# Token gathering for two expert pairs at once, an unrolled first round, a folded mixing stage and 18 weight slots in a mixing and mixture-of-experts block

## The chip, the cores and the metric

The kernel runs on one core of a Trainium2 chip. The metric is device time in microseconds (us) of one execution: the median of a few executions is compared, and one more execution is recorded by the profiler.

## What is computed

A block over 256 tokens of width 2048, all in float32: a norm, an input projection, a mixing of tokens, an output projection, a hierarchical mixture of experts with two of 16 experts for each token, and a last norm. From the reference:

```python
h = _rmsnorm(x, g_mix)
u = jnp.dot(h, w_in)                                   # 2048 x 2048
p = _multiscale_pool_minus_token(u_pool)               # centred means over 2, 4, 8, 16 tokens
p = jnp.einsum('bsgc,gce->bsge', p, w_pool).reshape(b, s, POOL_WIDTH) * pool_scale
f = _fourier_real(u_four)                              # real part of a 2-D DFT, 4 heads of 256 channels
f = jnp.einsum('bshd,hde->bshe', f, w_fourier).reshape(b, s, FOURIER_WIDTH)
x = x + jnp.dot(jnp.concatenate([p, f], axis=-1), w_out)
h2 = _rmsnorm(x, g_ffn)
# _hier_moe: best of 4 groups, best 2 of its 4 experts, softmax weights (combine)
act = jax.nn.silu(jnp.einsum('nd,edf->nef', hf, w_gate)) * jnp.einsum('nd,edf->nef', hf, w_up) * combine[:, :, None]
x = x + jnp.einsum('nef,efd->nd', act, w_down)         # experts of 2048 x 512, 2048 x 512, 512 x 2048
return _rmsnorm(x, g_final)
```

## The kernel before, in words

There are 256 tokens in two halves `t` of 128 (`TC` = 2), four column blocks of 512 (`NB`) and 16 chunks of 128 channels (`KK`). Semaphores are written out by hand; every engine runs its own program in order, and SyncE (SP) issues nearly all transfers in one queue.

1. **Input projection** (`half_products`, L376 to L390). Weights come as slabs of 1 MB in `slot[0..7]`. ScalarE casts half a slab to the rounded `w_hi` (L656), VectorE makes the rest `w_lo` (L834), and TensorE takes three products of rounded parts (L385 to L387). `u_block` scales the sums into `u` by the norm of each row.
2. **Mixing** (L409 to L456). Five units on TensorE, each of four groups or heads: token transform (L417), window means (L425), channel transform (L435), `w_pool` (L445) and `w_fourier` (L454). ScalarE and VectorE read each unit out; `unit_done`, `unit_act` and `unit_dve` count. The transform of a head over 256 tokens uses 129 cosines and 127 sines; VectorE adds and subtracts mirrored columns (L883 to L886).
3. **Output projection** in the same way as 1, residual added into `xs`, a copy `snap` (over `u`), router logits, top-2 selection, ranks (L930 to L980).
4. **Experts.** The 16 experts are taken as 8 pairs, each expert with at most 64 rows (`CAP`) in a round; the number of rounds is worked out on the chip and is 1 unless an expert has more rows. A pair has 24 slabs: 16 of gate and up (four groups `g`, two of each), 8 of down. For a pair, `pick` is a 0/1 matrix of 256 tokens by 2 x 64 rows. `gather` (L521) multiplies `snap` by `pick`, 4 chunks a time, into `bank[6]` or `bank[7]`, and VectorE scales it into `picked` (L1012). TensorE then runs, in `run_pair` (L576): the selection transposed (L580, L582), gate and up (`gate_up`, L546), one gather for the next pair, `act_rows` transposed (L593), two gathers for the next pair, the down product (`down`, L560) with two `scatter` calls (L572, L573) between its last chunks, the last gather for the next pair, and two more scatters. Between these stand ScalarE's silu (L746), VectorE's product (L1059), ScalarE's copy (L748), ScalarE's cast of a down block (L754), VectorE's rest of it (L1036) and VectorE's add into `xs` (L1045).
5. **Slots.** 16 slots of 1 MB go round: `ORDER` is 8 to 11, 0 to 7, 12 to 15. SP waits for `slot_free[s]` (set by the last product that reads a slab) and then issues the next load into the slot (L329, L332). Before the experts start, slots are filled as the output projection gives them up; 12 to 15 lie over its operands and wait for its end.
6. **Loops.** The experts run in a loop over rounds and, inside, over 4 turns of 2 pairs, on each engine; the engines load the round count ahead of it (L338, L616, L740, L1020).
7. **End.** GpSimd squares and scales the first two column blocks, ScalarE squares the others, VectorE and ScalarE form the last norm in `y`, and SP writes four parts (L348).

Of the kernel before, what the change touches and what calls it, by code (L numbers as in the profile page):

```python
# [42 lines left out]
SLOTS = 16  # L43
MIX_SLOTS = 8
LATE_SLOTS = 4
# [4 lines left out]
LAPS = TURN_PAIRS * PAIR_SLABS // SLOTS  # L50
# [13 lines left out]
def build(nc, x, g_mix, w_in, w_pool, pool_scale, w_fourier, w_out, g_ffn, w_group_router,  # L64
# [7 lines left out]
    with ctx:  # L72
# [9 lines left out]
        u = sb("u", [P, TC, D])  # L82
# [12 lines left out]
        rinv2 = sb("rinv2", [P, TC])  # L95
        sel = sb("sel", [P, TC, EXPERTS])
        comb = sb("comb", [P, TC, EXPERTS + 2])
        rank = sb("rank", [P, TC, EXPERTS + 2])
# [15 lines left out]
        pair_rank = sb("pair_rank", [P, TC, 2])  # L114
        pair_scale = sb("pair_scale", [P, TC, 3])
# [9 lines left out]
        slot += [sb(f"slot{i}", [P, SLOT]) for i in range(SLOTS - LATE_SLOTS, SLOTS)]  # L125
        picked = [sb(f"picked{i}", [P, KK, 2 * CAP]) for i in range(2)]
        expert_hi = sb("expert_hi", [2 * CAP, 2, BLK], f32r)
        expert_lo = sb("expert_lo", [2 * CAP, 2, BLK], f32r)
        silu = sb("silu", [2 * CAP, FF])
        act_rows = sb("act_rows", [2 * CAP, FF])  # L130
        act_cols = sb("act_cols", [P, FC, 2 * CAP])
        pick = sb("pick", [P, TC, 2 * CAP])
        put_t = sb("put_t", [2 * CAP, SEQ], f32r)
        slot_scale = sb("slot_scale", [2 * CAP, 2])
# [9 lines left out]
        snap = u[:, :, :].rearrange("p t (k c) -> p t k c", k=KK)  # L144
# [9 lines left out]
        AHEAD = 1  # L154
# [19 lines left out]
        u_out_act = sem("u_out_act")  # L174
        unit_done = sem("unit_done")
# [17 lines left out]
        pair_cols = sem("pair_cols")  # L193
        pick_ready = sem("pick_ready")
        scale_ready = sem("scale_ready")
        rank_moved = sem("rank_moved")
        swap_full = sem("swap_full")
        swap_free = [sem(f"swap_free{i}") for i in range(2)]
# [3 lines left out]
        down_lo = sem("down_lo")  # L202
        scaled = sem("scaled")
        pool_squares = sem("pool_squares")
        pool_block = sem("pool_block")
# [19 lines left out]
        U_AB, U_MEAN, U_PQ, U_WP, U_WF, UNITS = 0, 4, 8, 12, 16, 20  # L225

        U_PUT, U_ACT, SWAPS = 0, 2, 14
        U_GATHER = (1, 3, 4, 9)
        U_SCATTER = (5, 7, 10, 12)
        FIRST_GATHERS = KK // KPB  # L230
        PER_BANK = SWAPS // 2
        N_COS = SEQ // 2 + 1


        ORDER = [*range(MIX_SLOTS, SLOTS - LATE_SLOTS), *range(MIX_SLOTS), *range(SLOTS - LATE_SLOTS, SLOTS)]

        LOADED = [16 * 2 * NB * NB // MIX_SLOTS] * MIX_SLOTS + [32, 16, 16, 16] + [0] * LATE_SLOTS

        def slot_of(j):
            return ORDER[j % SLOTS]  # L240

        def freed(j, turn):
            return AHEAD + turn * LAPS + j // SLOTS + 1

        end_slot = [slot[slot_of(TURN_PAIRS * PAIR_SLABS - SLOTS + i)] for i in range(4)]
        gfin, y = end_slot[0], end_slot[1:3]
        block_squares = end_slot[3][:, 0:BLK]
        square_sum = [end_slot[3][:, (1 + t) * BLK:(2 + t) * BLK] for t in range(TC)]

        def wait_sum(engine, more, n, t):  # L250

            use = U_SCATTER[n] + t
            engine.wait_ge(swap_free[use % 2], more * (PAIRS * PER_BANK) + use // 2 + 1)
# [5 lines left out]
        def _(sp):  # L259
            for ahead in slot_free:  # L260
                sp.sem_inc(ahead, AHEAD)
# [37 lines left out]
            for s, at, view in ((8, 0, dft_tokens.rearrange("(s p) n -> p s n", p=P)),  # L299
                                   (8, TC * SEQ, dft_channels.rearrange("(s p) n -> p s n", p=P)),  # L300
                                   (9, 0, pool_windows.rearrange("(s p) n -> p s n", p=P)),
                                   (10, 0, w_pool.rearrange("g (s p) n -> p (g s) n", p=P)),
                                   (11, 0, w_fourier.rearrange("g (s p) n -> p (g s) n", p=P))):
# [8 lines left out]
            def load_turn(pairs, turn, first=False):  # L312

                for j in range(TURN_PAIRS * PAIR_SLABS):
                    i, k = divmod(j, PAIR_SLABS)
                    s = slot_of(j)
                    if k < 4 * NB:
                        src = (gate_v, up_v)[k % 4 // 2][bass.ds(pairs + i, 1), k // 4, k % 2]
                        dst = slot[s][:]
                    else:  # L320
                        src = down_v[bass.ds(pairs + i, 1), (k - 4 * NB) // FC, k % FC].rearrange("q p e m -> p (q e) m")
                        dst = slot[s][:].rearrange("p (e m) -> p e m", e=2)
                    if first and j < SLOTS:
                        if s < MIX_SLOTS:
                            sp.wait_ge(lo_ready, 2 * HALVES - 2 * (MIX_SLOTS - 1 - s))
                        if s >= SLOTS - LATE_SLOTS:
                            sp.wait_ge(half_used, 2 * HALVES)
                    else:
                        sp.wait_ge(slot_free[s], freed(j, turn) - 1)  # L329
                    if k < 4 * NB:  # L330
                        src = src.rearrange("q p m -> p (q m)")
                    sp.dma_start(dst, src).then_inc(slot_full[s], 16)  # L332

            load_turn(0, 0, first=True)
            with sp.Fori(1, TURNS) as q:
                load_turn(q * TURN_PAIRS, q)
            sp.wait_ge(rounds_ready, 1)
            more = sp.value_load(rounds[0:1, 0:1], min_val=1, max_val=MAX_ROUNDS)  # L338
            with sp.If(more > 1):
                with sp.Fori(1, more) as r:  # L340
                    with sp.Fori(0, TURNS) as q:
                        load_turn(q * TURN_PAIRS, r * TURNS + q)
            sp.wait_ge(slot_free[slot_of(TURN_PAIRS * PAIR_SLABS - SLOTS)], more * (TURNS * LAPS) + AHEAD)
# [9 lines left out]
        def _(pe):  # L353
            for ahead in swap_free:
                pe.sem_inc(ahead, PER_BANK - FIRST_GATHERS // 2)
# [53 lines left out]
            pe.wait_ge(slot_full[8], 32)  # L409
            for h in range(HEADS):  # L410
                if h % 2 == 0:
                    pe.wait_ge(u_out, NB - 1 + h // 2)
                    pe.wait_ge(u_out_act, NB - 1 + h // 2)
                for c in range(HC):
                    for s in range(TC):
                        col = D // 2 + h * HD + c * P
                        last = nc.tensor.matmul(bank[h][:, c * SEQ:(c + 1) * SEQ], u[:, s, col:col + P],  # L417
                                                slot[8][:, s * SEQ:(s + 1) * SEQ], start=s == 0, stop=s == TC - 1)
                last.then_inc(unit_done, 1)
            pe.wait_ge(slot_full[9], 16)  # L420
            for g in range(POOL_GROUPS):
                for c in range(HC):
                    for s in range(TC):
                        col = g * HD + c * P
                        last = nc.tensor.matmul(bank[4 + g][:, c * SEQ:(c + 1) * SEQ], u[:, s, col:col + P],  # L425
                                                slot[9][:, (g * TC + s) * SEQ:(g * TC + s + 1) * SEQ],
                                                start=s == 0, stop=s == TC - 1)
                last.then_inc(unit_done, 1)
            for h in range(HEADS):
                pe.wait_ge(unit_act, h + 1)  # L430
                for c in range(HC):
                    for part, (a, b) in enumerate(((0, N_COS), (N_COS, SEQ))):
                        for s in range(HC):
                            wcol = TC * SEQ + (part * HC + s) * HD + c * P
                            last = nc.tensor.matmul(bank[h][:, c * SEQ + a:c * SEQ + b], slot[8][:, wcol:wcol + P],  # L435
                                                    ab[:, h, s * SEQ + a:s * SEQ + b],
                                                    start=s == 0, stop=s == HC - 1)
                last.then_inc(unit_done, 1)
            pe.wait_ge(slot_full[10], 16)
            for g in range(POOL_GROUPS):  # L440
                pe.wait_ge(unit_dve, g + 1)
# [71 lines left out]
            def read_out(pair, use):  # L513

                pe.wait_ge(swap_free[use % 2], pair * PER_BANK + PER_BANK + use // 2 + 1)

            def bank_free(pair, use):

                pe.wait_ge(swap_free[use % 2], pair * PER_BANK + PER_BANK + use // 2)

            def gather(g, dst):  # L521

                for k in range(KPB):
                    for t in range(TC):
                        last = nc.tensor.matmul(dst[:, k * P:(k + 1) * P], snap[:, t, g * KPB + k],  # L525
# [620 lines left out]
```

## Time and profile before

| What | Value |
|---|---|
| Median of 3 runs | 736.35 us (735.33 to 736.43) |
| The profiled execution's own time | 738.03 us |
| Its span in the profile | 735.9 us |
| Granted TensorE clock, mean of the span | 0.989 |
| TensorE, VectorE, ScalarE busy | 691.2, 227.2, 144.2 us |
| DMA | 244.80 MB, mean 333 GB/s |
| Issues of w_gate, w_up, w_down | 64 each, 1 MB each |

The page is one execution taken by the hardware profiler. It has the busy time of each engine, 40 slices of the span with the busy tenths of the engines and of the DMA engines, the DMA queues, the chain of work that ended last (followed back from the end), and groups of instructions by line. An fp32 product shows as two records, an fp32 weight load too. The ends of products are modelled, so the distance from one record to the next tells more than the length of one.

### The profile page before, as it was taken

To read this page: it belongs to the slowest core of one execution; us is meant where nothing else is said; L and a number is where in the kernel's file an instruction comes from. 1 tells how busy PE (TensorE), PEld (TensorE's weight loads), DVE (VectorE), ACT (ScalarE), POOL (GpSimd) and SP (SyncE) were. 2 spreads that over 40 slices of the span, in tenths; PEclk is the share of its full clock that TensorE was granted. 3 is DMA by queue.
4 is the path that set the end of the run, shared out by engine and by line. 5 is a ranking of instruction groups with operands and counts; after the bars stand their busy time and mean duration, and the time that the engine had idled before them with its cause. 6 is when DMAs were issued, how large, how long until landed. Compare 5 with 4: busy or idle time off the path is not lost.

```text
span 735.9 us, 8590 instructions
## 1 busy us (share of the span) xinstructions
PE 691.2 (94%) x3412; PEld 394.8 (54%) x3412; DVE 227.2 (31%) x404; ACT 144.2 (20%) x209; POOL 11.8 (2%) x14
## 2 busy tenths in 40 slices
PE   5999999999999899999999999997999999899793
PEld 3887889887787635435435435432543543443341
DVE  2645434445554501411311321230240150131024
ACT  2563433334444000100100100100100010010005
POOL 0000000000000000000000000000000000000005
PEclk9999999999999999999999999999999999999997
DMA  9899951054956379999999999999999999999962
GB/s 294 278 365 293 322 171 58 1 172 171 376 205 227 165 260 392 427 416 389 426 423 405 426 425 413 414 422 421 415 425 420 415 426 423 401 426 426 414 248 114
DMA packets 62085, 244.80 MB, mean 333 GB/s; under 512 B 7280, under 2 KB 11248, under 8 KB 45552
## 3 DMA queue, kind: packets, MB, share of 16 engines
q1 hardware_dynamic: 61392, 244.26, 84.4%
q10 hardware_dynamic: 672, 0.26, 0.2%
q8 instruction: 14, 0.23, 0.1%
q14 instruction: 7, 0.06, 0.0%
HBM read 242.40 MB, written 2.10 MB: 332 GB/s over the span
## 4 chain that ended last, share of the span: by engine, by line
PE 61%; SPq 22%; DMA 9%; DVE 3%; issue 2%; ACT 2%; ACTq 0%; DVEq 0%
SPq L332 22%; PE bank L546 13%; PE bank L560 10%; PE bank L385 8%; PE bank L387 8%; PE bank L386 8%; DMA slot<-in_w_up 7%; PE bank L525 5%; PE bank L572 1%; DMA slot<-in_w_in 1%; PE bank L435 1%; DVE picked L1012 1%; PE bank L445 1%; PE bank L417 1%; PE bank L454 1%
## 5 line engine op out<-in xcount | busy, mean ns | idle before, releaser
L546 PE MATMUL bank<-slot,picked 128*64 128x512 f32 x1024 | 224.5, 594 | 13.9 <-DMA slot<-in_w_up 8.2
L546 PEld LDWEIGHTS bank<-slot,picked 128*64 128x64 f32 x1024 | 74.4, 137 | 157.1 <-issue 157.0
L560 PE MATMUL bank<-slot,act_cols 128*64 128x512 f32 x512 | 115.2, 597 | 0.0
L834 DVE TENSOR_TENSOR w_lo<-slot,w_hi 128x1024 fp32r<-128x1024 f32 x64 | 78.3, 1225 | 106.9 <-ACT w_hi L656 106.9
L385 PE MATMUL bank<-w_hi,tr_hi 128*128 128x512 f32 x256 | 102.6, 401 | 2.7 <-DVE tr_lo L827 2.5
L387 PE MATMUL bank<-w_hi,tr_lo 128*128 128x512 f32 x256 | 100.6, 393 | 0.0
L386 PE MATMUL bank<-w_lo,tr_hi 128*128 128x512 f32 x256 | 100.5, 392 | 0.0
L656 ACT CAST w_hi<-slot 128x1024 fp32r<-128x1024 f32 x64 | 67.0, 1048 | 101.2 <-PE bank L387 94.7
L1059 DVE SCALAR_TENSOR_TENSOR act_rows<-bank,slot_scale,silu 128x512 f32<-128x512 f32 x8 | 6.0, 751 | 230.9 <-ACT silu L746 230.9
L525 PEld LDWEIGHTS bank<-pick,u 128*128 128x128 f32 x576 | 67.2, 194 | 18.3 <-issue 13.6
L525 PE MATMUL bank<-pick,u 128*128 128x128 f32 x576 | 71.7, 281 | 2.8 <-DVE picked L1012 2.8
L560 PEld LDWEIGHTS bank<-slot,act_cols 128*64 128x64 f32 x512 | 34.6, 137 | 66.2 <-issue 65.2
L385 PEld LDWEIGHTS bank<-w_hi,tr_hi 128*128 128x128 f32 x256 | 48.5, 189 | 18.2 <-DVE tr_lo L827 3.1
L387 PEld LDWEIGHTS bank<-w_hi,tr_lo 128*128 128x128 f32 x256 | 48.4, 189 | 10.7
L746 ACT ACTIVATE silu<-bank,slot_scale 128x512 f32<-128x512 f32 x8 | 5.5, 687 | 247.9 <-PE bank L546 247.9
L386 PEld LDWEIGHTS bank<-w_lo,tr_hi 128*128 128x128 f32 x256 | 48.5, 190 | 8.9
L1045 DVE TENSOR_TENSOR xs<-bank,xs 128x512 f32<-128x512 f32 x64 | 42.0, 687 | 20.9 <-PE bank L573 20.9
L754 ACT CAST expert_hi<-bank 128x512 fp32r<-128x512 f32 x32 | 17.2, 589 | 152.4 <-PE bank L560 152.4
L1036 DVE TENSOR_TENSOR expert_lo<-bank,expert_hi 128x512 fp32r<-128x512 f32 x32 | 20.6, 686 | 83.3 <-ACT expert_hi L754 83.3
L1012 DVE TENSOR_TENSOR picked<-bank,gffn 128x512 f32<-128x512 f32 x36 | 24.9, 692 | 33.3 <-PE bank L525 33.3
L572 PE MATMUL bank<-expert_hi,put_t 128*128 128x512 f32 x64 | 30.1, 470 | 4.0 <-DVE picked L1012 2.5
L572 PEld LDWEIGHTS bank<-expert_hi,put_t 128*128 128x128 f32 x64 | 12.0, 187 | 27.0 <-DVE xs L1045 7.3
(129 smaller groups left out, 298.2 us busy)
## 6 DMA issues: line engine op xcount, KB each, us to landing
slot<-in_w_gate SPq DMA_DIRECT2D x64, 1024.0 KB, 21.9
slot<-in_w_up SPq DMA_DIRECT2D x64, 1024.0 KB, 24.2
slot<-in_w_down SPq DMA_DIRECT2D x64, 1024.0 KB, 19.4
slot<-in_w_out SPq DMA_DIRECT2D x16, 1024.0 KB, 5.1
slot<-in_w_in SPq DMA_DIRECT2D x15, 1024.0 KB, 11.9
xs<-in_x SPq DMA_DIRECT2D x4, 512.0 KB, 10.1
out_y<-slot SPq DMA_DIRECT2D x4, 512.0 KB, 3.9
slot<-in_w_in SPq DMA_DIRECT2D x2, 512.0 KB, 8.9
```

Source lines behind the costliest of these rows:

```text
L332: sp.dma_start(dst, src).then_inc(slot_full[s], 16)
L385: nc.tensor.matmul(dst, hi_t, hi_w, start=kk == 0, stop=False)
L386: nc.tensor.matmul(dst, hi_t, lo_w, start=False, stop=False)
L387: last = nc.tensor.matmul(dst, lo_t, hi_w, start=False, stop=kk == KK - 1)
L525: last = nc.tensor.matmul(dst[:, k * P:(k + 1) * P], snap[:, t, g * KPB + k], pick[:, t], start=t == 0, stop=t == TC - 1)
L546: last = nc.tensor.matmul(bank[which][e * CAP:(e + 1) * CAP, :], picked[i][:, kk, e * CAP:(e + 1) * CAP], slot[slabs[e]][:, k * BLK:(k + 1 ...
L560: last = nc.tensor.matmul(bank[2 + 2 * half + n][e * CAP:(e + 1) * CAP, :], act_cols[:, c, e * CAP:(e + 1) * CAP], slot[s][:, at:at + BLK] ...
L572: nc.tensor.matmul(dst, put_t[:, t * P:(t + 1) * P], expert_hi[:, n % 2], start=True, stop=False)
L656: nc.scalar.copy(w_hi[:, h], slot[j % MIX_SLOTS][:, h * HALF:(h + 1) * HALF]).then_inc(hi_ready, 1)
L834: nc.vector.tensor_tensor(w_lo[:, h], slot[j % MIX_SLOTS][:, h * HALF:(h + 1) * HALF], w_hi[:, h].bitcast(f32), ALU.subtract).then_inc(lo_ ...
L1012: nc.vector.tensor_tensor(dst[:, g * KPB:(g + 1) * KPB], bank[6 + b][:, :].rearrange("p (k c) -> p k c", k=KPB), gffn[:, g * KPB:(g + 1) * ...
L1045: nc.vector.tensor_tensor(cols, bank[6 + use % 2][:, :], cols, ALU.add).then_inc(swap_free[use % 2], 1)
```

## The change

1. **Mixing is folded.** The second half of the tokens is added to and subtracted from the first (`u_block`, blocks 2 and 3), so that even frequencies are taken from the sums and odd ones from the differences: each token transform has one product where it had two of twice the width. The same is done over the channels (VectorE, after ScalarE has copied half of a bank). The window means leave out columns that are zero (`REACH` is 136 of 256). The order of units is now means of groups 0 and 1, token transforms of heads 0 and 1, means 2 and 3, transforms 2 and 3, channel transforms, `w_pool`, `w_fourier`. ScalarE reads out the means, which VectorE did.
2. **Two pairs are gathered at once.** `pick` has 256 columns, `picked` is one buffer of 16 chunks by 256, filled in eight parts of two chunks. Four parts are gathered ahead of the turn, four between gate/up groups of the turn's first pair. `snap` has a place of its own.
3. **The first round is written out** without loops or register offsets; further rounds are a separate piece, behind a branch on the round count, which each engine loads after the first round.
4. **18 slots** for the first 18 slabs; slots 16 and 17 lie under buffers that are first written later (`expert_hi`, `expert_lo`; `silu`, `act_rows`, `act_cols`) and are used once. The ring after that has 16.
5. **The end.** All squares are ScalarE's, those of the first two blocks between its casts in the last pair; the last two sums go to banks 0 and 1; the first half of the rows is normalized ahead of the second.

The core of the diff:

```diff
-SLOTS = 16
+SLOTS = 18
-LATE_SLOTS = 4
+LATE_SLOTS = 6
+ONCE_SLOTS = 2
+WIDE = TURN_PAIRS * COLS
+PARTS = KK // 2
+AHEAD_PARTS = 4
...
+            def token_dft(h):
+
                 for c in range(HC):
-                    for s in range(TC):
-                        col = D // 2 + h * HD + c * P
-                        last = nc.tensor.matmul(bank[h][:, c * SEQ:(c + 1) * SEQ], u[:, s, col:col + P],
-                                                slot[8][:, s * SEQ:(s + 1) * SEQ], start=s == 0, stop=s == TC - 1)
+                    col = D // 2 + h * HD + c * P
+                    for odd in range(2):
+                        dst = bank[h][:, c * SEQ:(c + 1) * SEQ].rearrange("p (a b n) -> p a b n", a=2, b=2)[:, :, odd]
+                        last = nc.tensor.matmul(dst, u[:, odd, col:col + P],
+                                                slot[8][:, odd * P:(odd + 1) * P].rearrange("p (a n) -> p a n", a=2),
+                                                start=True, stop=True)
                 last.then_inc(unit_done, 1)
...
+            pe.wait_ge(slot_full[9], 16)
+            for g in range(POOL_GROUPS):
+                if g == 2:
+                    pe.wait_ge(slot_full[8], 32)
+                    pe.wait_ge(folded, 1)
+                    token_dft(0)
+                    token_dft(1)
+                window_means(g)
+            pe.wait_ge(folded, 2)
+            token_dft(2)
+            token_dft(3)
             for h in range(HEADS):
-                pe.wait_ge(unit_act, h + 1)
+                pe.wait_ge(unit_dve, h + 1)
...
+            def first_pair(turn):
+
+                pair = 2 * turn
+                gate_up(pair, 0)
+                gather_part(turn, 4)
+                gather_part(turn, 5)
+                gate_up(pair, 1)
+                gather_part(turn, 6)
+                gather_part(turn, 7)
+                if turn == 0:
+                    pe.wait_ge(scale_ready, 1)
+                put(pair)
+                gate_up(pair, 2)
+                gate_up(pair, 3)
+                put(pair + 1)
+                dst = take_bank(("act", pair))
+                pe.wait_ge(act_ready, pair + 1)
+                turn_act(dst).then_inc(swap_full, 1)
+                read_out(("act", pair))
+                down(pair, 0, range(FC))
+                down(pair, 1, (0,))
+                first_sums(pair, 0)
+                down(pair, 1, (1,))
+                first_sums(pair, 1)
+                down(pair, 1, (2, 3))
+                last_sums(pair)
+
+            def second_pair(turn):
...
+                for g in range(NB):
+                    gate_up(pair, g)
+                if ahead:
+                    pe.wait_ge(pick_ready, turn + 2)
+                    gather_part(turn + 1, 0)
+                dst = take_bank(("act", pair))
+                pe.wait_ge(act_ready, pair + 1)
+                turn_act(dst).then_inc(swap_full, 1)
+                if ahead:
+                    gather_part(turn + 1, 1)
+                read_out(("act", pair))
+                down(pair, 0, range(FC))
+                down(pair, 1, (0,))
+                first_sums(pair, 0)
+                down(pair, 1, (1,))
+                first_sums(pair, 1)
+                if ahead:
+                    gather_part(turn + 1, 2)
+                    gather_part(turn + 1, 3)
+                down(pair, 1, (2, 3))
+                last_sums(pair)
...
+                dve.wait_ge(u_out_act, b + 1)
+                nc.vector.scalar_tensor_tensor(out=u[:, 0, cols], in0=src[:, :], scalar=rinv[:, 1:2], in1=junk[:],
+                                               op0=ALU.mult, op1=ALU.add)
+                nc.vector.scalar_tensor_tensor(out=u[:, 1, cols], in0=src[:, :], scalar=minus[:], in1=junk[:],
+                                               op0=ALU.mult, op1=ALU.add).then_inc(folded, 1)
...
+            for h in range(HEADS):
+                dve.wait_ge(low_out, h + 1)
+                low, high = ab[:, h, 0:SEQ], bank[h][:, SEQ:2 * SEQ]
+                nc.vector.tensor_tensor(ab[:, h, SEQ:], low, high, ALU.subtract)
+                nc.vector.tensor_tensor(low, low, high, ALU.add).then_inc(unit_dve, 1)
...
+                for n in range(NB):
+                    if pair == LAST and n >= 2:
+                        for t in range(TC):
+                            use = order[("sum", pair, n - 2, t)]
+                            act.wait_ge(swap_free[use % 2], use // 2 + 1)
+                            act.wait_ge(last_squares, TC * (n - 2) + t + 1)
+                            square(t, n - 2).then_inc(last_squares, 1)
+                    used(pair, 4 * NB + (n // 2 + 1) * FC - 1)
```

Here `put` is the selection of a pair, `turn_act` the transposes of `act_rows`, `first_sums` and `last_sums` the scatters of blocks 0 and 1 and of blocks 2 and 3 (the latter for all of one half of the tokens, then the other).

## Rows read from the trace of the kernel before

**Rows 1.** The page: TensorE's line, then GB/s in 40 slices.

```profile
PE 691.2 (94%) x3412; PEld 394.8 (54%) x3412; DVE 227.2 (31%) x404; ACT 144.2 (20%) x209; POOL 11.8 (2%) x14
...
GB/s 294 278 365 293 322 171 58 1 172 171 376 205 227 165 260 392 427 416 389 426 423 405 426 425 413 414 422 421 415 425 420 415 426 423 401 426 426 414 248 114
```

**Rows 2.** The chain that ended last, in time: start, length, what.

```profile
247.41 7.97 PE bank L525 x64
...
257.41 27.62 PE bank L546 x128
...
291.63 8.73 PE bank L560 x40
...
300.36 0.43 PE bank L572
...
304.48 3.61 PE bank L560 x16
...
313.73 27.62 PE bank L546 x128
...
360.81 3.61 PE bank L560 x16
...
370.06 27.62 PE bank L546 x128
...
665.07 27.38 DMA slot<-in_w_up
692.59 3.65 PE bank L546 x16
...
715.71 3.61 PE bank L560 x16
```

**Rows 3.** Busy time by stretch; the last two columns are DMA share and GB/s.

```profile
265.00:270.00 5.00, 5.00 (x26) 1.72 (x24) 0.00 (x0) 0.00 (x0) 0.00 (x0) 1.00 1.01 294
...
420.00:540.00 120.00, 113.80 (x578) 50.42 (x575) 26.04 (x53) 9.10 (x15) 0.00 (x0) 1.00 1.02 419
540.00:660.00 120.00, 112.37 (x567) 49.46 (x567) 25.76 (x53) 8.21 (x14) 0.00 (x0) 1.00 1.02 419
```

**Rows 4.** The timeline of SP's issues: start, length, line, what.

```profile
261.01 11.18 SPq L332 DMA_DIRECT2D slot<-in_w_down  x8
...
676.10 20.32 SPq L332 DMA_DIRECT2D slot<-in_w_down  x6
698.06 0.37 SPq L344 DMA_DIRECT2D slot<-in_g_final  x1
```

**Rows 5.** The chain again, in the mixing stage (five units).

```profile
106.71 6.91 PE bank L417 x32
...
120.52 7.14 PE bank L435 x64
...
134.58 6.91 PE bank L454 x32
```

**Rows 6.** Groups by line and shape: busy us, mean ns, idle before.

```profile
L686 ACT COPY mid<-bank 128x512 f32<-128x512 f32 x4 | 2.3, 585 | 4.4 <-PE bank L417 4.4
L885 DVE TENSOR_TENSOR u<-u 128x254 f32<-128x254 f32 x4 | 1.7, 417 | 0.0
```

**Rows 7.** DMA queues in 300 to 360 us: packets, MB, share.

```profile
q8 instruction: 2, 0.03, 0.2%
```

**Rows 8.** The timeline of the last pair, ScalarE and VectorE.

```profile
696.29 0.69 ACT L746 ACTIVATE silu<-bank,slot_scale 128x512 f32<-128x512 f32 x1 [36.27 <-PE bank L546]
697.10 0.75 DVE L1059 SCALAR_TENSOR_TENSOR act_rows<-bank,slot_scale,silu 128x512 f32<-128x512 f32 x1 [30.87 <-ACT silu L746]
...
698.70 0.58 ACT L748 COPY act_cols<-bank 128x512 f32<-128x512 f32 x1 [1.72 <-PE bank L593]
...
720.03 1.29 DVE L1036 TENSOR_TENSOR expert_lo<-bank,expert_hi 128x512 fp32r<-128x512 f32 x2 [3.46 <-ACT expert_hi L754]
...
722.82 1.30 DVE L1045 TENSOR_TENSOR xs<-bank,xs 128x512 f32<-128x512 f32 x2 [0.22 <-PE bank L573]
```

More of the change, by code:

```diff
@@ L237, in build @@
+        REACH = SEQ // 2 + max(WINDOWS) // 2
         LOADED = [16 * 2 * NB * NB // MIX_SLOTS] * MIX_SLOTS + [32, 16, 16, 16] + [0] * LATE_SLOTS
[L239 to L248, printed above, removed]
@@ L255, in build @@
+        spent = [slab_slot.count(s) for s in range(SLOTS)]
+        gfin = slot[slab_slot[SLABS - len(RING)]]
+        y = [slot[slab_slot[SLABS - len(RING) + 1 + t]] for t in range(TC)]
         block = ctx.enter_context(nc.Block())
@@ L510, in _ @@
             keep_warm(WARM[3])
[L513 to L523, printed above, removed]
-                    for t in range(TC):
-                        last = nc.tensor.matmul(dst[:, k * P:(k + 1) * P], snap[:, t, g * KPB + k],
-                                                pick[:, t], start=t == 0, stop=t == TC - 1)
-                last.then_inc(swap_full, 1)
@@ new lines, in down, with scatter @@
+            def down(pair, half, chunks):
+                for c in chunks:
+                    j = pair * PAIR_SLABS + 4 * NB + half * FC + c
+                    s = slab_slot[j]
+                    pe.wait_ge(slot_full[s], LOADED[s] + 16 * (slab_turn[j] + 1))
+                    down_rows(half, c, s)
+            def scatter(i, n, t, dst):
+                rows = put_t[:, i, t * P:(t + 1) * P]
+                nc.tensor.matmul(dst[:, :], rows, expert_hi[:, n % 2], start=True, stop=False)
+                return nc.tensor.matmul(dst[:, :], rows, expert_lo[:, n % 2], start=False, stop=True)
@@ L628, in _ @@
+            with pe.If(more > 1):
+                for t in range(2):
+                    pe.wait_ge(swap_free[t], (len(uses) + 1 - t) // 2)
+                pe.wait_ge(last_added, 2)
+                with pe.Fori(1, more) as r:
+                    with pe.Fori(0, TURNS) as q:
+                        more_turn((r - 1) * TURNS + q)
         @block.scalar
@@ new lines, in filled, with part_out, selection_out, product_out @@
+            def filled(name):
+                use = order[name]
+                dve.wait_ge(swap_full, use + 1)
+                return bank[6 + use % 2], swap_free[use % 2]
+            def part_out(turn, q):
+                src, free = filled(("part", turn, q))
+                picked_out(q, src).then_inc(free, 1)
+            def selection_out(pair):
+                src, free = filled(("put", pair))
+                put_out(pair % 2, src).then_inc(free, 1)
+            def product_out(pair):
+                use = order[("put", pair)]
+                dve.wait_ge(swap_free[use % 2], use // 2 + 1)
+                dve.wait_ge(silu_ready, pair + 1)
+                product(pair % 2).then_inc(act_ready, 1)
@@ new lines, in rest_out, with sum_out, first_half @@
+            def rest_out(pair, n):
+                dve.wait_ge(down_hi, pair * NB + n + 1)
+                low_of(n).then_inc(down_lo, 1)
+            def sum_out(pair, n, t):
+                src, free = filled(("sum", pair, n, t))
+                add(t, n, src).then_inc(free, 1)
+            def first_half(pair):
+                rest_out(pair, 0)
+                rest_out(pair, 1)
+                for n in range(2):
+                    for t in range(TC):
+                        sum_out(pair, n, t)
@@ new lines, in second_half @@
+            def second_half(pair):
+                rest_out(pair, 2)
+                rest_out(pair, 3)
+                for t in range(TC):
+                    for n in (2, 3):
+                        if pair == LAST and t:
+                            dve.wait_ge(last_full, n - 1)
+                            add(t, n, bank[n - 2]).then_inc(last_added, 1)
+                        else:
+                            sum_out(pair, n, t)
+            for q in range(AHEAD_PARTS):
+                part_out(0, q)
```

710 lines of the change are left out of this document (423 added, 287 removed).

## The prediction

> **What bounds the kernel now.** I read the page first. Its TensorE share of 94% is an average that hides two limits, so the slices come next: DMA runs at some 390 to 427 GB/s from slice 16 to slice 38, and falls to 58 and 1 GB/s in slices 7 and 8, the mixing stage [rows 1]. Early on the chip has DMA to spare and waits for TensorE; in the expert stage both are nearly full. The chain in time [rows 2] tells which of them ends last. Its gate/up blocks of pairs 0, 1 and 2 start at 257.41, 313.73 and 370.06: 56.32 us a pair, all TensorE. At the end a slab of w_up lands at 665.07 + 27.38 = 692.45, and gate/up goes on only at 692.59. So the stage begins bound by TensorE and ends bound by the stream of weights.
>
> How far apart are the two limits? I use one marker, the end of a pair's last down chunk, "c3". It is 360.81 + 3.61 = 364.42 for pair 1, which is 364.42 - 313.73 = 50.69 after that pair's start; for pair 7 it is 715.71 + 3.61 = 719.32 [rows 2]. At TensorE's pace alone c3 of pair 7 would be 257.41 + 7 x 56.32 + 50.69 = 702.3. The stream costs the other 17.0 us. A slab is 1.0486 MB; at 419 GB/s [rows 3] it takes 2.50 us, so 24 slabs take 60.1 us against 56.3. A faster TensorE in the expert stage alone would therefore buy nothing late in the kernel: the stream has to start earlier or be shorter. It starts over at 261.01, when the first slots are freed by the first gate/up block [rows 4]; before that all 16 slots are full.
>
> **Part 1, the folded mixing stage.** Before, it is five units from 106.71 to 134.58 + 6.91 = 141.49 without a gap: four of 6.91 us (32 records of 256 columns, 216 ns each) and one of 7.14 (64 records of 128 columns, 112 ns) [rows 5]. After: the token transform has 32 records of 128 columns, 32 x 0.112 = 3.6; the window means 32 of 136 columns, 32 x 0.112 x 136/128 = 3.8; the channel transform 32 of about 128, 3.6; the two weight units stay at 6.91. Sum 24.8 against 34.8: **-10.0**. New waits: the fold needs a ScalarE copy and two VectorE operations more for a block of u, and per head a copy and two operations on 256 columns, priced by 0.59 and 0.42 us [rows 6]. The unit order covers them: window means of groups 0 and 1 and token transforms of heads 0 and 1 (3.7 us) run while the last block is folded (0.7 + 2 x 0.75, by the like of 0.69 to 0.75 in [rows 8]), and head 0's sums are done long before the channel transform starts at about 7.4 us. If that cover is gone, each head costs at most copy plus two operations, 4 x 1.4 = 5.6. I take 0.2 of it: -9.8, bounds -4.4 and -10.0.
>
> **Part 2, the start of the experts.** Before: 64 gather records in 7.97 us, then a last `picked`, a wait and the selection, so that gate/up starts at 257.41, 2.03 us after the last gather record [rows 2]. After: the moving operand is 256 wide, and only half of the 16 contraction chunks is gathered ahead. That is 32 records of 256 columns; the nearest row for such a record is 216 ns [rows 5], against 124.5 ns for one of 128 [rows 2]: 6.9 us, and gate/up follows at once since its first parts were read out earlier and the selection is put off. -1.1 - 2.0; I give back 0.2: **-2.9** (bounds -1 and -3.3). Gate/up starts at 257.41 - 9.8 - 2.9 = 244.7.
>
> **Part 3, two more slots.** Two slabs of the first 18 need no freed slot: 2 x 2.50 = **-5.0** on the stream. Both slots are used once; the ring stays 16.
>
> **Part 4, TensorE in the expert stage.** Gathers for a turn of two pairs: before 128 records of 128 columns, 128 x 0.1245 = 15.9; after 64 of 256, 64 x 0.216 = 13.8. But the old gathers stood where TensorE waits for others, and now most stand elsewhere. Between gate/up's end (257.41 + 27.62 = 285.03) and the down product (291.63) pass 6.60 us [rows 2], filled by gathers. The bare chain there, from the last pair: gate/up ends at 692.59 + 3.65 = 696.24, silu, product, transpose, copy, until 698.70 + 0.58 = 699.28 [rows 2, 8], that is 3.1 us. After c3 the old kernel needs 370.06 - 364.42 = 5.64 us to the next gate/up; without a gather I build it from cast, rest and adds: the rest of block 2 is ready 1.36 us after c3 (720.03 + 0.65 against 719.32), then four sums follow at the pace of the adds, 0.69 each [rows 8]: 4.2 (bounds 3.1, the four scatters alone, and 5.6, today's). First pair of a turn: 27.62 gate/up + 6.9 for four gathered parts + 0.7 selection + 0.4 for four more switches between gather and gate/up (about 0.1 each, an estimate: a scatter's first product takes 0.43 after a down chunk, some 0.2 over the pace of 512 columns [rows 2]) + 3.1 + 16.47 from down to c3 (50.69 - 27.62 - 6.60) + 4.2 = 59.4. Second pair: two parts cover the chain, 4.2; two stand before the last chunks, 3.5; 27.62 + 4.2 + 16.47 + 3.5 + 4.2 = 56.0. A turn is 115.4 against 112.65: TensorE becomes **slower** by 2.7 a turn. That is allowed, since 48 slabs take 120.
>
> **The sum.** TensorE's path to c3 of pair 7: 244.7 + 3 x 115.4 + 59.4 + 27.62 + 3.1 + 16.47 = 697.5. The stream's path: the first slot is freed 12.7 earlier, two slabs fewer, so the last w_up lands at 692.45 - 12.7 - 5.0 = 674.8; with 3.65 + 3.1 + 16.47 c3 is at 698.0. Both limits meet at 698 (719.32 before). Where two limits are level they hinder each other: the gathers now inside the first gate/up blocks free slots more slowly (the gather of two parts is 3.5 us in which no slab is used), and the stream starts sluggishly, at 294 GB/s in 265 to 270 [rows 3]. I add 1.5: 699.5, **-19.8**.
>
> **The tail.** From c3 to the end pass 735.9 - 719.32 = 16.6 us. The last gather and its `picked` go (-1.0), and rows 0 to 127 are normalized ahead of the others (about -1.2). But ScalarE now squares two sums between its casts of blocks 2 and 3 (two at about the 0.7 us of an operation, +1.6 with their read-outs), and VectorE and ScalarE load the round count and branch over the further rounds here, no longer ahead of the experts. The nearest row for this is SyncE: its last weight issue ends at 676.10 + 20.32 = 696.42, the next one, behind the same load and branch, starts at 698.06: 1.64 us [rows 4]. Sum **+1.0** (bounds -1 and +3.3).
> The Trainium skill, Runtime: NRT & Kernel Launch, section Instruction fetch mechanics, says that fetch runs ahead in sequence and that a taken branch to a target not yet fetched stalls the engine. The 1.64 us would agree. By that rule the removed loops should pay something back too, and the tail would be the dear place.
> For the loops the rows show nothing to gain: from c3 of pair 0 (304.48 + 3.61 = 308.09) to the next gate/up are 5.64 us without a backward branch, and across the branch after pair 1 also 5.64 [rows 2].
>
> In all -19.8 + 1.0 = -18.8. The profiled execution's own time is 738.03 with a span of 735.9; it becomes 719.2 and 717.1. The median of the runs shown is 736.35, 1.7 below the profiled one: **717.6**.
>
> **Rivals.**
> 1. The fold is held by VectorE and ScalarE instead: the mixing stage keeps its length. For it: per head a copy and two operations in a row; against it: the order above, and both engines idle more than half of this stage. Price: the whole 9.8 comes back, 727.4. Chance 0.1.
> 2. Slower: code. Written out, the expert stage must be fetched as it runs. Before, fetches stand only in its first turn: 2 packets in 300 to 360 [rows 7], none after 420. Written out, some 2 packets in 60 us follow to the end, about 14 more, all while the DMA engines are full. If each stalls TensorE by more than 18.8/14 = 1.3 us the gain is gone; at one slab's 2.50 us each, 14 x 2.5 = 35, the time is 753. Against it: in 300 to 360 the same fetches under the same load left the pace at 56.32. Chance 0.06.
> 3. The tail is dear: branch and load cost their 1.64 us on both engines in turn, and no gain comes from the reordering: +4.5 for +1.0, 721.1. It is the way that the skill's rule on branches points to. Chance 0.17.
> 4. Better: the waits on ScalarE and VectorE after c3 shrink to the scatters (4.2 to 3.1, 7 times) and the stream gains the bytes per second of its best slices, 426 for 419 [rows 1] (166 slabs by 0.04 = 6.9): both paths fall by some 7, 710. Chance 0.15.
> 5. It doesn't do what it says: a 256-wide fp32 gather runs no faster per column than today's (249 ns a record): 64 x 0.033 = 2.1 a turn, 8 in all on TensorE, 725. Against it: four units of 216 ns [rows 5]. Chance 0.05.
> Forecast: 0.47, itself good for 714 to 722.
>
> **The numbers.** The range must reach the rivals 1, 3, 4 and 5 and leaves out the code rival and the far ends: 707 to 728. About 0.2% is what a measurement here can tell from no change. Faster: 0.92; same: 0.02 (a small code stall); slower: 0.06.
>
> **What would show it.** Right, step by step: the mixing units take about 25 us and the output projection starts near 132 instead of 141; the first gate/up starts near 245; the first refill is issued near 248; a turn takes 115 to 120; waits of gate/up for w_up and w_gate shrink from 17 us to a few; c3 of the last pair is near 699. Wrong: gaps in the mixing units before a head (rival 1); TensorE idle with no releaser in the expert stage beside an instruction packet (rival 2); a gap over 2 us between VectorE's last add and its first reduction (rival 3); gather records at 250 ns (rival 5). The forecast fails most easily where two limits are level: if the stream is slowed by some per cent, 2% of 415 us is 8 us.

## The result, and the profile after

| | Before | After |
|---|---|---|
| Median of 20 runs each | 736.39 us | 730.59 us (723.18 to 732.66) |
| The profiled execution's own time | 738.03 us | 727.63 us |
| Its span | 735.9 us | 725.7 us |
| Granted TensorE clock, mean | 0.989 | 0.980 |

The ratio is 0.9907 (95% interval 0.9886 to 0.9929): 0.9% faster, where 717.6 us, 2.6%, was forecast. The forecast is missed by 13.0 us: the profiled execution is 727.63 - 719.2 = 8.4 over its forecast; besides, it lies 3.0 under the median of its kernel, where the forecast had it 1.6 over the median.

The page after, TensorE's and the instruction queue's lines (rows 1 and 7 of before answer to them):

```profile
PE 676.2 (93%) x3060; PEld 367.0 (51%) x3060; DVE 220.2 (30%) x367; ACT 142.7 (20%) x214; POOL 5.2 (1%) x8
...
q8 instruction: 26, 0.43, 0.2%
...
L614 PE MATMUL bank<-slot,picked 128*64 128x512 f32 x1024 | 225.9, 599 | 0.0
```

Gate/up (now L614) has no idle time before it: at no point does it wait for a slab. Before, it waited at the end for a slab of w_up [rows 2]. TensorE has become the bound to the end.

The chain that ended last in the kernel after, in time (start, length, what):

```profile
104.20 1.85 PE bank L470 x16
106.05 1.78 PE bank L459 x16
...
111.47 3.57 PE bank L491 x32
115.05 6.91 PE bank L500 x32
121.96 6.91 PE bank L509 x32
...
235.43 7.15 PE bank L583 x32
242.58 7.02 PE bank L614 x32
249.59 3.65 PE bank L583 x16
...
264.47 13.93 PE bank L614 x64
278.47 1.28 ACT L914
279.77 0.70 ACT silu L914
...
282.76 10.50 PE bank L642 x40
...
305.81 28.46 PE bank L614 x128
...
385.60 13.93 PE bank L614 x64
399.62 0.70 ACT silu L914
...
402.61 10.50 PE bank L642 x40
...
425.08 27.62 PE bank L614 x128
452.70 1.94 PE bank L583 x8
454.66 0.70 DVE picked L1230
...
482.13 7.02 PE bank L614 x32
...
521.04 8.80 PE bank L642 x40
...
599.54 7.76 PE bank L614 x32
...
660.43 28.69 PE bank L614 x128
...
705.11 3.61 PE bank L642 x16
```

Mixing takes 121.96 + 6.91 - 104.20 = 24.67 us (24.8 forecast), the first gate/up starts at 242.58 (244.7), and c3 of the last pair is at 705.11 + 3.61 = 708.72 (699.5). From there to the end pass 17.0 (17.6). So the loss, 9.2 on c3, arises between 242.58 and 708.72. Equal work has two lengths there: the block of 40 down products is 8.80 at 521.04 and 10.50 at 282.76 and 402.61; 128 gate/up products are 27.62 at 425.08 and 28.46 and 28.69 elsewhere.

Busy time by stretch shows why; PEclk, the granted clock of TensorE, is the third number from the end:

```profile
283.50:286.00 2.50, 2.50 (x8) 0.73 (x6) 0.00 (x0) 0.00 (x0) 0.00 (x0) 0.52 0.99 413
...
401.00:403.50 2.50, 1.52 (x8) 0.86 (x10) 1.47 (x6) 0.59 (x1) 0.00 (x0) 0.91 1.01 423
403.50:406.00 2.50, 2.50 (x8) 0.72 (x6) 0.00 (x0) 0.00 (x0) 0.00 (x0) 0.50 1.01 419
...
599.00:601.50 2.50, 2.50 (x8) 0.67 (x8) 1.11 (x2) 0.00 (x0) 0.00 (x0) 0.60 1.02 423
660.00:662.50 2.50, 2.50 (x8) 0.77 (x8) 0.90 (x2) 0.00 (x0) 0.00 (x0) 0.51 1.01 419
```

The granted clock fell to its lower level (1.2 for 2.4 GHz) there, and a fifth time at 303.5 to 306, 0.61. Each time TensorE had stood still for most of the time just before, for ScalarE and VectorE: after the gate/up of a turn's first pair (down follows 3.08 later, 399.53 to 402.61, and 4.36 later in the first turn, with the load of a table in it), or before the last sums of a pair (1.4 from the last down chunk to the first sum). In the expert stage of before there is no such fall: from 250 to 725 us its PEclk is 1.00 in every 2.5 us (see also [rows 3]); its gathers stood in these waits.

### The profile page after: what moved, and what is told of

It reads as the page before. It is cut to its first block, busy times and chain, and to the rows that moved or that the text cites. A ratio compares the mean times of both kernels' runs of the same rounds, so it can differ in the third digit from the quotient of the medians.

```text
span 725.7 us, 7280 instructions
## 1 busy us (share of the span) xinstructions
PE 676.2 (93%) x3060; PEld 367.0 (51%) x3060; DVE 220.2 (30%) x367; ACT 142.7 (20%) x214; POOL 5.2 (1%) x8
## 4 chain that ended last, share of the span: by engine, by line
PE 90%; DVE 4%; ACT 3%; issue 1%; DMA 1%; ACTq 0%; DVEq 0%
PE bank L614 31%; PE bank L642 16%; PE bank L429 8%; PE bank L583 8%; PE bank L431 8%; PE bank L430 8%; PE bank L658 3%; PE bank L659 2%; DVE xs L1253 1%; PE bank L500 1%; PE bank L509 1%; DMA gmix<-in_g_mix 1%; PE bank L406 1%; DVE expert_lo L1247 1%; ACT expert_hi L950 1%
## 5 line engine op out<-in xcount | busy, mean ns | idle before, releaser
L614 PE MATMUL bank<-slot,picked 128*64 128x512 f32 x1024 | 225.9, 599 | 0.0
L614 PEld LDWEIGHTS bank<-slot,picked 128*64 128x64 f32 x1024 | 72.4, 138 | 144.5 <-issue 143.8
L642 PE MATMUL bank<-slot,act_cols 128*64 128x512 f32 x512 | 118.6, 611 | 3.4 <-ACT act_cols L918 3.4
L583 PE MATMUL bank<-pick,snap 128*128 128x256 f32 x256 | 60.2, 387 | 1.5 <-DVE xs L1253 1.0
L583 PEld LDWEIGHTS bank<-pick,snap 128*128 128x128 f32 x256 | 47.6, 191 | 18.7 <-issue 9.5
L1230 DVE TENSOR_TENSOR picked<-bank,gffn 128x512 f32<-128x512 f32 x32 | 22.1, 692 | 93.6 <-PE bank L583 93.6
L658 PEld LDWEIGHTS bank<-expert_hi,put_t 128*128 128x128 f32 x64 | 12.3, 192 | 42.0 <-DVE expert_lo L1247 28.5
```

What stands on the lines that cost most here:

```text
L583: last = nc.tensor.matmul(dst[:, j * WIDE:(j + 1) * WIDE], snap[:, t, 2 * q + j], pick[:, t], start=t == 0, stop=t == TC - 1)
L614: last = nc.tensor.matmul(bank[which][e * CAP:(e + 1) * CAP, :], picked[:, kk, at:at + CAP], slot[slabs[e]][:, k * BLK:(k + 1) * BLK], sta ...
L642: last = nc.tensor.matmul(bank[2 + 2 * half + n][e * CAP:(e + 1) * CAP, :], act_cols[:, c, e * CAP:(e + 1) * CAP], slot[s][:, at:at + BLK] ...
L658: nc.tensor.matmul(dst[:, :], rows, expert_hi[:, n % 2], start=True, stop=False)
```

## The experiments

**The theories.** A: the gain was lost where gathers no longer cover the waits of the expert stage, and most of it not through the waits, which were in the forecast, but through the clock that falls behind them. Against it stand that the turn is dearer by its own work (256-wide gathers, switches, new waits on VectorE), that the stream of weights is still the bound and gave less than forecast, and that TensorE's path alone decides, so that a cure there brings back the whole forecast. The expectations letter these differently in places; go by the numbers they tell. Every time below is a median; "before" is that of the same comparison (735.67 for experiments 1 to 4, 734.68 for the next three runs, 736.45 for the last four). The comparisons ran on several chips, so between them the ratios to before weigh more than the bare times.

**1. Work put into the wait.** Two products ahead of the wait for the activations in a turn's first pair and one behind the transposes, into a bank that is free there:

```diff
                 dst = take_bank(("act", pair))
+                hold(5, 2)
                 pe.wait_ge(act_ready, pair + 1)
                 turn_act(dst).then_inc(swap_full, 1)
+                hold(5, 1)
```

> The changed kernel with dummy products (two while TensorE waits for the product of the first pair of each turn, one while it waits for the copy of the transposed rows), written to a bank that is free there. They stand inside waits, so they shorten no path. Theory A (the granted clock falls to half after TensorE's waits, and a fallen stretch costs about 1.7 us): the two half-clock stretches behind these waits (283.6 and 403.0 in the changed kernel's profile) go, the down product behind them takes 8.8 instead of 10.5 us, 3 to 5 us less than the changed kernel. Rival B (the lost time is the waits themselves, with the clock of no account): no change, or up to 1 us more.

Measured: 725.31 us, ratio 0.9868 (0.9851 to 0.9886). The chain of this kernel around the same places, and its end:

```profile
276.94 1.28 ACT L921
...
281.16 8.80 PE bank L642 x40
...
395.47 1.40 PE bank L681 x4
...
397.98 8.80 PE bank L642 x40
```

And the clock in the block at 397.98:

```profile
401.00:403.50 2.50, 2.50 (x14) 0.86 (x12) 0.00 (x0) 0.00 (x0) 0.00 (x0) 1.00 1.01 419
```

Work that serves nothing makes the kernel faster than the changed one, by 5.3 us from median to median and by 0.0039 of before, 2.9 us, from ratio to ratio; the two intervals just touch (0.9886). No wait is removed and nothing else is moved; the down blocks that took 10.50 take 8.80. That is the clock; one fall is left in the expert stage, at 534. That the changed kernel's three falls before last sums are down to this one, at another pair, is not the edit's doing as far as this shows: it does not touch those waits, and this profile is of the fastest of five runs (722.43). And a second bound appears: the last w_up lands at 678.9, gate/up waits for it, and c3 is at 702.27.

**2. The same ahead of the last sums too**, besides the edit of experiment 1:

```diff
             def last_sums(pair):
+                hold(0, 2)
                 for t in range(TC):
```

> As x1, and two dummy products more ahead of the last sums of each pair, where TensorE waits for ScalarE's cast and VectorE's rest. Theory A: no half-clock stretch is left in the expert stage (five in the changed kernel's profile), 8 to 10 us less than the changed kernel, median near 721, and the runs lie closer together. Rival B: no change or up to 2 us more, since a dummy product may end after the wait.

Measured: 726.05 us, 0.9869 (0.9854 to 0.9884), no better than experiment 1; the 721 of theory A is missed. In the profiled execution the clock stays up in the expert stage until 687, yet the last gate/up waits for its slab until 680.18: the stream bounds here. A fall at 687 then makes the last down block 10.50 instead of 8.80.

**3. Useful work in the other wait.** The first gate/up group of the next pair stands ahead of the last sums:

```diff
                 down(pair, 1, (2, 3))
+                gate_up(pair + 1, 0)
                 last_sums(pair)
```

> The changed kernel with the first gate/up group of the next pair moved ahead of a pair's last sums, so that TensorE has 7 us of useful work where it waits for the cast and the rest. Same loads in the same order. Theory A with the waits counted: the 4.2 us from the last down chunk to the next gate/up shrink to the four sums (about 2), 7 times 2 = 14 us, and three of five half-clock stretches (5 us) go: 19 us less on TensorE's path. If the stream of weights then becomes the bound, as the forecast's second path says (last down chunk near 698), only 10 to 12 us: median near 719. Rival C (the stream is no bound before 690): the whole 19 us, median near 712.

Measured: 724.78 us, 0.9853 (0.9818 to 0.9888). Both forecasts, 719 and 712, are missed. It is as much as experiment 1 gave, by another cure, and again the last slab comes late, at 679.0. The clock falls at 280, 512, 628 and 686 in its profile, always in the wait that this edit does not touch, and nowhere before the last sums. As the edit shortens a wait too, its gain alone does not tell the clock from the wait; experiment 1 does.

**4. 16 slots**, in the changed kernel:

```diff
-SLOTS = 18
-LATE_SLOTS = 6
-ONCE_SLOTS = 2
+SLOTS = 16
+LATE_SLOTS = 4
+ONCE_SLOTS = 0
```

> The changed kernel with 16 slots, without the two that are used once. If TensorE alone is the bound of the changed kernel (its gate/up has no waits for weights in the profile), no change: within 1 us. If the stream still decides, 5 us more (two slabs of 2.5 us).

Measured: 731.28 us, 0.9924 (0.9896 to 0.9951); the changed kernel with 18 has 0.9907 (0.9886 to 0.9929). In the changed kernel the two slots buy nothing that can be measured.

**5. Folding alone.** The kernel before with item 1 of the change (`u_block`, the order of the units, the read-outs, the tables) and nothing else of it:

```diff
-        U_AB, U_MEAN, U_PQ, U_WP, U_WF, UNITS = 0, 4, 8, 12, 16, 20
+        U_MEAN, U_AB = (0, 1, 4, 5), (2, 3, 6, 7)
+        U_PQ, U_WP, U_WF, UNITS = 8, 12, 16, 20
...
+                    token_dft(0)
+                    token_dft(1)
+                window_means(g)
```

> The kernel before with the folded mixing stage alone: loops, 16 slots, one-pair gathers and the end as before. Mixing 24.7 us for 34.8. Theory A (the unwritten cost of the change lies in the expert stage, where gathers no longer cover the waits): here they still do, so the whole stage starts some 10 us earlier and, being bound by the stream, ends 10 us earlier but for a slow start of the stream: 726 to 729, no half clock in the expert stage. If the fold gives its gain back even here, above 732. If gathers of two pairs, slots and the written-out round are worth what was forecast for them (9 in all), this kernel stays at 726 and the changed kernel with its waits covered lies well below it; if they are worth nothing together, both lie level at about 725.

Measured: 727.48 us, 0.9901 (0.9883 to 0.9920), 7.2 less than before, as expected, and with no fall of the clock in the expert stage of its profile. Its chain:

```profile
104.94 1.85 PE bank L432 x16
...
122.70 6.91 PE bank L471 x32
...
245.71 27.62 PE bank L563 x128
...
654.40 27.60 DMA slot<-in_w_up
```

Mixing is 122.70 + 6.91 - 104.94 = 24.67, the last w_up lands at 682.00, 10.45 before 692.45 [rows 2]. The fold alone does as much as the whole change. The other parts, forecast at 9, brought nothing on top of it in the changed kernel.

**6. Both cures together**, experiments 1 and 3, and the table of silu loaded ahead by an extra silu right behind the exponentials of the router, since the load of 1.28 us (278.47, above) stood exposed:

```diff
             nc.scalar.activation(exps[:], to_exp[:], ACT.Exp).then_inc(exp_ready, 1)
+            nc.scalar.activation(junk[:, 0:TC], junk[:, 0:TC], ACT.Silu)
```

> The changed kernel with both cures: products in the wait for the activations, the next pair's first gate/up group ahead of the last sums, and the table of silu loaded ahead (1.28 us less once). Theory A with the stream as the second bound: the last w_up lands at about 679 as in the two runs with one cure each, last down chunk 702 to 704, time 724 to 726, no less than these. If TensorE were still the bound, each cure adds up: 719 to 721. No half clock in the expert stage.

Measured: 719.73 us, 0.9797 (0.9773 to 0.9820). My expectation of 724 to 726 was wrong: the stream was not fixed at 679. Once more, beside variants:

> The kernel with both cures and the early table once more, beside the variants of it below, on one chip: 719 to 721, last w_up landing near 676.

Measured: 720.01 us, 0.9791 (0.9769 to 0.9814). The end of its chain:

```profile
646.87 27.64 DMA slot<-in_w_up
674.64 3.67 PE bank L614 x16
...
695.75 3.61 PE bank L642 x16
```

The last w_up lands at 674.51 (674.8 forecast), c3 is 695.75 + 3.61 = 699.36 (699.5), and the profiled execution takes 718.17 (719.2). The forecast's path of the stream is met here, in a kernel whose waits are filled; that c3 agrees to 0.1 is luck in part. In this profile the clock falls at 681, and the chain's last block of 40 down products takes 10.24 for 8.80, which the forecast did not have; in the first profile of this kernel there is no fall, the slab lands at 676.02, and c3 is at 699.45. TensorE's path is not the forecast's either: its waits are shorter than the sum had them.

**7. What the slots are worth, and what opens a hole in the stream.** First experiment 1 with 16 slots, then experiment 6 with 16.

> The changed kernel with products in the wait for the activations and 16 slots in place of 18. If the stream is the bound once the clock is held, the two slots are worth up to 2 x 2.50 = 5.0 now: 728 to 731 against 725.3 with 18, last w_up near 684. If TensorE is the bound, or the early stretch without free slots loses what the two slots give: 725 to 726.

> Both cures and the early table with 16 slots. If the stream is the bound now, each of the two slots is worth its 2.50 us: last w_up near 681, 724 to 726. If slots are worth nothing because transfers wait elsewhere: 719 to 721.

Measured: 724.52 us, 0.9859 (0.9833 to 0.9884), no worse than experiment 1 with 18; and 724.35 us, 0.9834 (0.9811 to 0.9857), against 720.01 with 18. So with both cures the two slots are worth 4.3 of the 5.0 forecast (3.2 from ratio to ratio, with intervals that just overlap; the last w_up lands at 681.65 in place of 674.51 and 676.02). With one cure they are worth nothing that the medians show, though in the profiles the last w_up lands at 681.36 with 16 slots and 678.86 with 18. The stream tells why. Its slices in the changed kernel, and SP's issues there and in experiment 6 (its second comparison):

```profile
305.00:307.50 2.50, 2.50 (x8) 0.63 (x9) 1.38 (x2) 0.00 (x0) 0.00 (x0) 0.51 1.01 423
307.50:310.00 2.50, 2.50 (x14) 0.83 (x12) 0.00 (x0) 0.00 (x0) 0.00 (x0) 1.00 0.11 46
310.00:312.50 2.50, 2.50 (x14) 0.84 (x12) 0.00 (x0) 0.00 (x0) 0.00 (x0) 1.00 0.48 84
```

```profile
299.27 2.04 SPq L374 DMA_DIRECT2D slot<-in_w_up  x2
310.26 11.18 SPq L374 DMA_DIRECT2D slot<-in_w_down  x8
```

```profile
294.70 2.04 SPq L374 DMA_DIRECT2D slot<-in_w_up  x2
299.83 14.12 SPq L374 DMA_DIRECT2D slot<-in_w_down  x8
```

In the changed kernel the DMA engines are nearly idle for some 4 us behind 307.5, in the middle of the stage: the next slots come free only with pair 1's gate/up, TensorE reaches that late (305.81), and the two extra slots have merely made the stream arrive there sooner. The DMA share of the stretch 300 to 320 is 0.82 in the changed kernel and 0.92 with 16 slots (experiment 4); 0.92 in experiment 1 and 1.01 with 16 slots; 1.01 in experiment 6 and 1.02 with 16 slots. In experiment 6 gate/up of pair 1 begins ahead of pair 0's last sums. So it does in experiment 3, at 1.02, but there the stream has its hole earlier, at 285 to 290 (0.56 and 0.70), where the clock has fallen.

**8. The table of silu.** Experiment 6 without the early load, then the changed kernel with the early load alone.

> Both cures, but the table of silu loaded where the changed kernel loads it, behind the first gate/up. If the two cures carry the gain: 720 to 722, at most the 1.28 us of the load more. If the table load is what opens the hole in the stream near 300 us (slots come free later there), the hole of some 4 us of transfers is back: last w_up near 679, 723 to 725.

> The changed kernel with only the table of silu loaded ahead. If its 1.28 us behind the first gate/up is a plain term of the sum: 729 to 730 against 730.6, the half clock in the expert stage as before. If it is what sets off the first fall of the clock (at 283 us) and the hole in the stream behind it: 725 to 727, with no half clock before 300.

Measured: 721.70 us, 0.9805 (0.9781 to 0.9830), and 727.26 us, 0.9877 (0.9845 to 0.9908). Against 720.01 and 730.59 the load costs about its 1.28 us in the first and perhaps 3.3 in the second; in both pairs the intervals overlap, so neither is settled. The hole is settled: with both cures and the late table no 2.5 us between 245 and 690 have a DMA share below 0.8, and the last w_up lands at 676.57, so the table's load alone does not open it. With the early table alone it is still there, at 302.5 to 307.5 (0.72 and 0.75). In the profile of the changed kernel with the early table the falls at 283 and 303 are gone, but there are seven others, from 357 to 692, where the changed kernel had five in all.

## Why the prediction was wrong

**The step that failed: Part 4**, "TensorE in the expert stage". It built a first pair of 59.4 and a second of 56.0 from durations at full clock, and took the waits of 3.1 and 4.2 at their bare length, with no term for the granted clock behind them. The lengths were right: 3.08, and 4.23 after four of the seven pairs (421 to 425, for one: 425.08 - 420.85). But the clock does not stay up through these bare waits every time, and with the old gathers in them it did: no fall in the expert stage of before or of experiment 5. From the first gate/up to the last c3 the forecast had 697.5 - 244.7 = 452.8; the profile has 708.72 - 242.58 = 466.1, that is 13.3 more (TensorE starts 2.1 ahead of the forecast, and the forecast's c3 has 2.0 for the stream and the hindrance on top of TensorE's path; so c3 itself is 9.2 late):

- 7.8 in the five falls: down blocks 2 x (10.50 - 8.80) = 3.4; gate/up behind the last sums 0.84 + 0.74 + 1.07; these sums themselves, from the record behind VectorE's add to the next gate/up, 1.94, 2.02 and 1.82 for 1.33, together 1.8.
- 1.3 for the table of silu, of which the sum had nothing (278.47).
- 3.2 in the second pairs, 57.05 for 56.0 at full clock. The two gathered parts do not cover the middle quite: the second waits for VectorE's `picked` (452.70 to the down block at 457.40 are 4.70 for 4.2), and the two before the last chunks wait 0.7 for an add.
- 1.0 in the first pairs, 59.65 for 59.4.

The first kind was in no bound or rival. Experiment 1 shows it for the falls behind the gate/up, and the 20 runs of the changed kernel agree: the six with a mean clock of 0.973 took 731.69 to 732.66, the three with 0.987 took 723.18 to 724.53. For the three falls before the last sums it is read from the profile: experiment 2 is without them and gains nothing on experiment 1, because without the falls the stream bounds the end. TensorE's path would have been 708.72 - 7.8 = 700.9, an estimate, and the stream of experiment 1 puts c3 at 702.27. The other three kinds are read from the profile too; only the table's load was taken out by itself (experiment 8). Whether the clock falls in a given wait is not settled by the wait's length: 3.0 us at 518.05 to 521.04 end with a block of 8.80, the same wait at 399.62 with one of 10.50. In the kernel of experiment 5, with gathers in the waits, six runs lie between 726.66 and 729.10.

The Trainium skill, TensorE: Matmul & The Clock Gate, section A second HAM failure mode: psum-queue depth-cycling, tells of a kernel whose TensorE idles briefly between groups of products, so that its clock goes up and down between the two levels. The stretches above agree with it, at 0.50 to 0.61 behind waits of 1.4 to 4.4 us. The Trainium skill's same page, section What's actually happening, puts the penalty of the clock's ramp, there the one at a kernel's start, below 1% of a typical kernel's span; the five falls here, in the middle of the work, are 7.8 of 725.7, 1.1%, and more than half of the 13.3.

**Where the expected gain went.** The fold and the start brought what was forecast: the first gate/up 257.41 - 242.58 = 14.8 earlier, 2.5 of them before the mixing stage (106.71 to 104.20), where the forecast had nothing. All kernels with the folded mixing start it earlier in their profiles, at 104.1 to 105.5; with one profile of before, whether that is the change's doing is not shown. Of the other 12.3 the fold has 10.1 (9.8 forecast), the start 2.2 (2.9). Then TensorE's new path cost more than its share, so that it and no longer the stream bounded the end, and the slots had nothing to shorten. Where the waits are filled (experiment 6), the stream's path does end near the forecast's 698; that both limits meet there is shown by no run.

**Point by point.**
- The bound before: right. Experiment 5 changes nothing behind the mixing stage, and the last w_up lands as much earlier as mixing is shorter.
- Part 1: right in size; no gap stands between the units.
- Part 2: the records took 7.15 for 6.9; 0.7 short.
- Part 3: about right in size (4.3 in experiment 7 of 5.0), hidden in the changed kernel.
- The sum: "Where two limits are level they hinder each other" was priced at 1.5. The hole at 307.5 is of this kind; experiments 1 and 3 show the stream at 679 for 674.8, 4.2 late, of which experiment 6 has at most 1.2 left (674.51 and 676.02).
- The tail: 17.0 for 17.6; rival 3 (16.6 + 4.5 = 21.1) is out. By the Trainium skill's rule on taken branches the tail was to be the dear place; these 17.0 do not bear that out.
- Rival 2, code: 26 packets for 14 in all, 12 more where about 14 were expected, and second pairs at full clock take 57.05 in each turn, with packets beside them (five in 540 to 660). No stall.
- Rival 5: the 256-wide gather takes 7.15 / 32 = 223 ns a record, not 250.
- The range, 707 to 728, had no case in which TensorE alone falls behind by 9; 725 in rival 5 was the nearest, with the wrong cause.

**Open.** Whether the two-pair gather and the written-out round are worth anything over experiment 5 with 18 slots was not tried. Experiment 6 is 7.8 us below experiment 5 in the same comparison (719.73 and 727.48); how much of that is slots and how much the rest stays open. So does what decides whether a wait costs the clock. Experiment 6 is the best version here: 720 us, 2.1% under before.

## What to carry to other kernels

An operation that is moved out of a wait takes its cover with it: ask not only how long the bare wait is, but what the granted clock does to the work behind it, and look at the PEclk column behind each wait that the new order exposes. Where a wait can't be filled with useful work, a few products into an unused bank may pay. More buffers only help a stream that is the bound to the end; if the consumer is late once, they make the producer idle sooner.

## What the runs showed that was not expected

- The clock fell behind waits of 1.4 to 4.4 us of a TensorE that was busy for 93% of the span, and not behind every such wait. The runs of the changed kernel spread over 9.5 us (723.18 to 732.66), the fastest with the highest mean clock (0.987) and the slowest with the lowest (0.973).
- Three useless products a turn (two of 1.40 us together, one of 0.65) take 5.3 us off the median (2.9 by the ratios).
- The two slots are worth 4.3 us in one order of the products and nothing that the medians show in another.
